# One interleaved cross-attention stage for prompt and samples, with column groups and earlier cache loads

## What was changed

The three stages become one, `Cross`. It has one instruction order per engine in which the work for prompt blocks and samples alternates.

- The 8 loads of cached keys are issued by ScalarE behind tile `first` of the queries, the 8 of cached values behind tile `first + 4`.
- The memory's keys are transposed and stored during the mixer's output tiles (`key_turn`, tiles 8 and 9 of the Gemm). The memory's values are transposed inside `Cross` and stored there.
- The cached keys are transposed in 16 half turns through two PSUM banks; ScalarE copies one bank, VectorE the other, each back into the half of the key buffer that has just been read.
- Scores of the samples: each head's matmuls write 32 PSUM rows of their own (`32 * h`), so four consecutive matmuls lie in four column groups of the array. The sample's query stands in a zeroed block of 32 columns. The values go the same way: 64 matmuls of 128 columns in place of 16 of 512, and the selection of the own head falls away.
- Scores of prompt blocks now share one pair of banks, results one bank.

Its core in the diff:

```diff
-class KvTurn(Turn):
...
-class CrossPrompt(Stage):
+def key_turn(k, tiles, i, m, layer, keys):
...
+    four = lambda b: b[:, 0:512]
+    turn = Turn(k, f"key_turn{layer}", [([(m.k_t[:, h, s * P:s * P + P], h * P) for h in range(4)], four, m.k_tok[:, s, :])
+                                        for s in range(2)], 6)
...
+    def store(act, n):
+        act.wait_ge(turn.free.s, turn.base + 2)
+        k.store(k.O["mem_k"][layer, 0].rearrange("(s p) h d -> p s (h d)", p=P), m.k_tok[:, :, :])
...
+    def turn_keys(pe):
+        pe.wait_ge(keys.normed_out.s, keys.base + 4)
+        turn.pe(pe)
+    follow(tiles, i, lambda dve, n: turn.dve(dve), lambda act, n: turn.act(act), turn_keys)
+    follow(tiles, i + 1, None, store)
...
+class Cross(Stage):
...
+        self.qz = k.small(f"xs_q{layer}", [P, 4, 256])
+        self.pz = k.small(f"xs_p{layer}", [P, 2, 4, 256])
+        self.ss, self.o = k.small(f"xs_s{layer}", [P, MEM]), k.small(f"xs_o{layer}", [P, P])
...
+    def load_keys(self, act, n):
+        k, m = self.k, self.m
+        for b in range(8):
+            act.dma_start(m.kc[b][:, :, :], k.A["cache_mem_k"][self.l, b].rearrange("(s p) h d -> p s (h d)", p=P))\
+               .then_inc(k.keys_here.s, 16)
...
+    def load_values(self, act, n):
+        k, m = self.k, self.m
+        for b in range(8):
+            act.dma_start(m.vc[b][:, :, :], k.A["cache_mem_v"][self.l, b].rearrange("(s p) h d -> p s (h d)", p=P))\
+               .then_inc(k.values_here.s, 16)
...
+    def pe_ring(self, pe, i):
+        if i >= 2:
+            pe.wait_ge((self.ring_dve if i % 2 else self.ring_act).s, 9 * self.l + i // 2)
+    def pe_keys(self, pe, i):
+        k, m, ps, b, a = self.k, self.m, self.k.ps, i // 2, i % 2
+        if i == 0:
+            pe.wait_ge(k.keys_here.s, 128 * (self.l + 1))
+        self.pe_ring(pe, i)
+        for h in range(2):
+            for s in range(2):
+                last = pe.transpose(ps[:, 5 + a, 256 * h + s * P:256 * h + s * P + P],
+                                    m.kc[b][:, s, (2 * a + h) * P:(2 * a + h) * P + P], k.c("ident"))
+        last.then_inc(self.ring.s, 1)
...
+    def key(self, b, h):
+        return self.m.kc[b][:, h % 2, 256 * (h // 2):256 * (h // 2) + 256]
+    def pe_sample_scores(self, pe):
+        ps, l = self.k.ps, self.l
+        pe.wait_ge(self.q_ready.s, l + 1)
+        pe.wait_ge(self.ring_act.s, 9 * l + 8)
+        pe.wait_ge(self.ring_dve.s, 9 * l + 8)
+        for b in range(8):
+            for h in range(4):
+                last = pe.matmul(ps[32 * h:32 * h + 32, 7, 0:MEM], self.qz[:, h, 32 * b:32 * b + 32], self.key(b, h),
+                                 start=b == 0, stop=b == 7)
+        last.then_inc(self.s_scores.s, 1)
...
+    def pe_sample_values(self, pe):
+        k, m, ps = self.k, self.m, self.k.ps
+        pe.wait_ge(k.values_here.s, 128 * (self.l + 1))
+        pe.wait_ge(self.s_pt.s, self.l + 1)
+        for b in range(8):
+            for s in range(2):
+                for h in range(4):
+                    last = pe.matmul(ps[32 * h:32 * h + 32, 7, 0:P], self.pz[:, s, h, 32 * b:32 * b + 32],
+                                     m.vc[b][:, s, h * P:h * P + P], start=b + s == 0, stop=b == 7 and s == 1)
+        last.then_inc(self.s_pv.s, 1)
...
-        k, m, ps = self.k, self.m, self.k.ps
         self.pe_scores(pe, 0)
+        for i in range(8):
+            self.pe_keys(pe, i)
         self.pe_scores(pe, 1)
...
+        for i in range(8, 12):
+            self.pe_keys(pe, i)
+        self.pe_turn(pe, 0)
+        for i in range(12, 16):
+            self.pe_keys(pe, i)
+        for s in range(2):
+            self.pe_memory(pe, s)
+        self.pe_scores(pe, 2)
+        self.pe_values(pe, 0)
+        self.pe_sample_scores(pe)
+        self.pe_turn(pe, 1)
+        self.pe_scores(pe, 3)
+        self.pe_values(pe, 1)
+        self.pe_sample_turn(pe)
+        self.pe_turn(pe, 2)
+        self.pe_values(pe, 2)
+        self.pe_sample_values(pe)
+        self.pe_turn(pe, 3)
+        self.pe_sample_out(pe)
+        self.pe_values(pe, 3)
...
+    def dve_sample_queries(self, dve):
+        k, m = self.k, self.m
+        k.dve_link(dve.memset(self.qz[:, :, :], 0.0))
+        dve.tensor_copy(self.qz[:, :, 0:256:33], m.q[:, :, SEQ:TOK]).then_inc(self.q_ready.s, 1)
+        dve.memset(self.pz[:, :, :, :], 0.0)
+    def dve_keys(self, dve, i):
+        self.ring_copied(dve, i)
+        dve.tensor_copy(self.m.kc[i // 2][:, :, 256:512], self.k.ps[:, 6, :].rearrange("p (h q) -> p h q", h=2))\
+           .then_inc(self.ring_dve.s, 1)
...
     k.small.reset(2080)
     buffers = [k.small(f"qk_{n}{l}", [P, TOK]) for n in ("sq", "rstd0", "rstd1")]
     keys = CrossNorm(k, tiles, 0, [(m.k_t[:, h, :], V_KN + l) for h in range(4)], buffers)
+    key_turn(k, tiles, 8, m, l, keys)
+    k.mid.reset()
+    m.kc = [k.mid(f"kc{l}{b}", [P, 2, 512]) for b in range(8)]
+    k.big.reset(k.big.size - 2 * DC * TOK * 4)
+    m.vc = [k.big(f"vc{l}{b}", [P, 2, 512]) for b in range(8)]
+    cross = Cross(k, m, l)
+    follow(tiles, first, None, cross.load_keys)
+    follow(tiles, first + 4, None, cross.load_values)
+    k.small.reset(2080 + 3 * TOK * 4)
     norm = NextNorm(k, V_XATT + DC * l, k.xc, (keys.rstd_ready, keys.base + 4))
...
-    s += [KvTurn(k, m, l), CrossPrompt(k, m, l), CrossSample(k, m, l)]
+    s.append(cross)
     w = k.A["mem_wo"][l]
```

More of the change, by code:

```diff
@@ L1725, in __init__ @@
[L1725 to L1729, removed]
+        (self.ring, self.ring_act, self.ring_dve, self.q_ready, self.s_scores, self.s_max, self.s_exps, self.s_probs,
+         self.s_turned, self.s_pt, self.s_pv, self.s_o, self.s_oturn) = k.xs_signals
+        self.n0, self.l, self.m = layer * NBLK, layer, m
@@ new lines, in pe_values @@
+    def pe_values(self, pe, n):
+        m, ps = self.m, self.k.ps
+        pe.wait_ge(self.pt_ready.s, self.n0 + n + 1)
+        if n:
+            pe.wait_ge(self.out.s, self.n0 + n)
+        else:
+            pe.wait_ge(self.ring_act.s, 9 * (self.l + 1))
+            pe.wait_ge(self.ring_dve.s, 9 * (self.l + 1))
+        for h in range(4):
+            for s in range(2):
+                last = pe.matmul(ps[:, 4, h * P:h * P + P], m.v_tok[:, s, h * P:h * P + P],
+                                 self.pt[:, h, s, :], start=s == 0, stop=s == 1)
+        last.then_inc(self.pv.s, 1)
@@ L1740, in pe, with pe_sample_out @@
+    def pe_sample_out(self, pe):
+        k, ps = self.k, self.k.ps
+        pe.wait_ge(self.s_o.s, self.l + 1)
+        pe.transpose(ps[:, 7, 0:P], self.o[:, :], k.c("ident")).then_inc(self.s_oturn.s, 1)
     def pe(self, pe):
-        k, m, ps = self.k, self.m, self.k.ps
         self.pe_scores(pe, 0)
+        for i in range(8):
+            self.pe_keys(pe, i)
         self.pe_scores(pe, 1)
[L1744 to L1760, removed]
@@ L1779, in dve @@
         self.dve_max(dve, 0)
+        self.dve_sample_queries(dve)
+        for i in range(1, 8, 2):
+            self.dve_keys(dve, i)
         self.dve_max(dve, 1)
         self.dve_probs(dve, 0)
[L1782 to L1790, removed]
+        for i in range(9, 16, 2):
+            self.dve_keys(dve, i)
@@ L1801, in act_exps, with act_turned @@
         ins.then_inc(self.exps.s, 1)
-    def act(self, act):
[L1804 to L1809, removed]
+    def act_turned(self, act, n):
+        ps = self.k.ps
+        act.wait_ge(self.turned.s, self.n0 + n + 1)
+        for a in range(2):
+            ins = act.activation(self.pt[:, 2 * a:2 * a + 2, :, :],
+                                 ps[:, 2 + a, :].rearrange("p (h s q) -> p h s q", h=2, s=2), ACT.Copy)
+        ins.then_inc(self.pt_ready.s, 1)
```

230 lines of the change are left out of this document (110 added, 120 removed).

## The program it belongs to

```python
def memory_kv(mem, g, wk, wv, k_norm):
    hm = rmsnorm(mem, g)
    k = rmsnorm((hm @ wk).reshape(bsz, mlen, MEM_HEADS, MEM_HEAD_DIM), k_norm)
    v = (hm @ wv).reshape(bsz, mlen, MEM_HEADS, MEM_HEAD_DIM)
    return k, v

def cross_attn(h, mk, mv, wq, q_norm, wo):
    q = rmsnorm((h @ wq).reshape(bsz, t, MEM_HEADS, MEM_HEAD_DIM), q_norm)
    s = jnp.einsum('bthd,bmhd->bhtm', q, mk) * (MEM_HEAD_DIM ** -0.5)
    p = jax.nn.softmax(s, axis=-1)
    o = jnp.einsum('bhtm,bmhd->bthd', p, mv).reshape(bsz, t, MEM_WIDTH)
    return o.astype(h.dtype) @ wo
```

## The kernel as it stood

| | before |
|---|---|
| median of 3 runs | 2067.34 us (2065.93 to 2068.23) |
| the profiled execution's own time | 2066.06 us |
| its span in the trace | 2064.3 us |
| PE busy | 1817.6 us (88%) |
| VectorE, ScalarE busy | 834.6 us (40%), 615.8 us (30%) |
| layer 0, last matmul of the query and value tiles to the first one of `wo` | 460.77 to 557.38 us |
| the same of layer 1 | 1560.95 to 1654.20 us |

### Its profile

How to read it: one execution, slowest core, us unless ns; L and a number is a source line. 1 busy time by engine, 2 the same in 40 slices (tenths; PEclk the granted TensorE clock), 3 DMA queues, 4 the chain that set the end, 5 groups by cost and what they waited for, 6 DMA issues and landing times.

```text
span 2064.3 us, 30998 instructions
## 1 busy us (share of the span) xinstructions
PE 1817.6 (88%) x13264; PEld 1668.7 (81%) x13264; DVE 834.6 (40%) x1195; ACT 615.8 (30%) x1054; POOL 589.6 (29%) x260
## 2 busy tenths in 40 slices
PE   6895786995999999999899977866896899999997
PEld 5894455994599999999899955755895499999997
DVE  4445366533152121226865244659653152111211
ACT  3234212442243232323341211315343243232311
POOL 2330000440044444443443300001341044444442
PEclk9997565997999999999999975668998999999999
DMA  4221002335043333333233212214136023333332
GB/s 119 74 81 43 21 24 41 93 90 186 5 124 94 91 94 91 95 91 82 75 94 87 72 50 65 59 41 133 57 98 214 1 84 92 93 93 92 92 94 81
DMA packets 294042, 170.61 MB, mean 83 GB/s; under 512 B 18839, under 2 KB 281159, under 8 KB 293754
## 3 DMA queue, kind: packets, MB, share of 16 engines
q1 hardware_dynamic: 253016, 123.85, 21.2%
q10 hardware_dynamic: 40890, 44.79, 7.1%
HBM read 155.91 MB, written 13.84 MB: 82 GB/s over the span
## 4 chain that ended last, share of the span: by engine, by line
PE 78%; DVE 11%; ACT 4%; ACTq 2%; issue 2%; DMA 1%; SPq 0%; POOL 0%; DVEq 0%
PE banks L377 21%; PE banks L379 20%; PE banks L378 20%; ACTq L1808 2%; PE banks L1859 2%; PE banks L864 1%; PE banks L1870 1%; ACT w_hi L427 1%; PE banks L1848 1%; PE banks L2384 1%; PE banks L2505 1%; ACT xa_s L1798 1%; PE banks L682 1%; PE banks L2464 1%; PE banks L1758 1%
## 5 line engine op out<-in xcount | busy, mean ns | idle before, releaser
L438 POOL TENSOR_TENSOR w_lo<-w_raw,w_hi 128x1024 fp32r<-128x1024 f32 (+2 forms) x256 | 589.4, 2303 | 1449.8 <-ACT w_hi L427 1449.7
L377 PE MATMUL banks<-xn_hi,w_hi 128*128 128x260 f32 (+1 forms) x1920 | 550.0, 286 | 15.9 <-issue 13.8
L379 PE MATMUL banks<-xn_hi,w_lo 128*128 128x260 f32 (+1 forms) x1920 | 545.3, 284 | 0.0
L378 PE MATMUL banks<-xn_lo,w_hi 128*128 128x260 f32 (+1 forms) x1920 | 543.5, 283 | 0.0
L427 ACT ACTIVATE w_hi<-w_raw 128x1024 fp32r<-128x1024 f32 (+2 forms) x256 | 253.1, 989 | 944.6 <-PE banks L379 915.8
L377 PEld LDWEIGHTS banks<-xn_hi,w_hi 128*128 128x128 f32 (+1 forms) x1920 | 361.3, 188 | 18.4 <-issue 14.5
L378 PEld LDWEIGHTS banks<-xn_lo,w_hi 128*128 128x128 f32 (+1 forms) x1920 | 361.1, 188 | 1.3
L379 PEld LDWEIGHTS banks<-xn_hi,w_lo 128*128 128x128 f32 (+1 forms) x1920 | 360.9, 188 | 0.7
L379 PE MATMUL banks<-hid_hi,w_lo 128*128 128x260 f32 x1024 | 289.4, 283 | 0.0
L377 PE MATMUL banks<-hid_hi,w_hi 128*128 128x260 f32 x1024 | 289.2, 282 | 0.0
L378 PE MATMUL banks<-hid_lo,w_hi 128*128 128x260 f32 x1024 | 288.4, 282 | 0.0
(11 more groups left out here) (477 smaller groups left out, 2602.1 us busy)
## 6 DMA issues: line engine op xcount, KB each, us to landing
w_raw<-in_ffn_w SPq DMA_DIRECT2D x128, 512.0 KB, 3.9
w_raw<-in_odd_w_in SPq DMA_DIRECT2D x36, 512.0 KB, 3.8
kc<-in_cache_mem_k ACTq DMA_DIRECT2D x16, 512.0 KB, 8.1
vc<-in_cache_mem_v ACTq DMA_DIRECT2D x16, 512.0 KB, 10.9
w_raw<-in_even_w_in SPq DMA_DIRECT2D x14, 512.0 KB, 3.8
w_raw<-in_odd_w_out SPq DMA_DIRECT2D x24, 256.0 KB, 2.7
w_raw<-in_mem_wk SPq DMA_DIRECT2D x8, 512.0 KB, 3.7
w_raw<-in_mem_wq SPq DMA_DIRECT2D x8, 512.0 KB, 3.7
```

The costliest lines, as they stand in the source:

```text
L377: pe.matmul(out, hi[:, kk, 0:m], r, start=kk == 0, stop=False)
L378: pe.matmul(out, hi[:, kk, 0:m], q, start=False, stop=False)
L379: last = pe.matmul(out, lo[:, kk, 0:m], r, start=False, stop=kk == nk - 1)
L438: pool.tensor_tensor(k.w_lo[n % RING][:, view[0], view[1]], k.w_raw[n % RING][:, view[0], view[1]], k.w_hi[n % RING][:, view[0], view[1]]. ...
```

## A guess before measuring

PE was taken as the bound, 78% of the span. Per layer, stage 63.1 plus Gemm 9.2 gives 72.3 us against 96.6 and 93.25: -45.2 in all, so 2022 us, range 1990 to 2062.

## On the chip

Faster: a run takes 2.8% less time than it did.

The changed kernel takes 2006.66 us (median of 4 runs, 2004.77 to 2007.47) against 2067.14; the ratio is 0.9721, with an interval of 0.9697 to 0.9745. The forecast was 2022, range 1990 to 2062.

What follows compares the result with a forecast made beforehand.

Steps and rivals of the forecast that it cites:

- Column groups: Samples' matmuls in the new stage: four groups run beside each other, scores 3.8 us and values 4.1 us.
- The first rival: Samples' matmuls: column groups take turns, scores 15.3 and values 16.4 us, 2070 in all, no gain; chance 0.08.
- The path of the stage: Longest chain of waits through the new cross-attention stage: 52.1 us at full clock, of which 30.1 is PE's.
- The steps a to g: Seven consecutive stretches of the new stage's longest path, from block 0's scores to the last values, 52.1 us together.
- The clock: New stage: PE's 30.1 us divided by a granted clock of 0.75, adding 10.0 us a layer.
- The second rival: New stage: clock stays at half throughout, +20.1 us a layer over the forecast, 2062; chance 0.09.
- Key loads: Gemm ahead of the stage: 6.12 us of issue on ScalarE, of which 2.5 us a layer come through.
- Value loads: Gemm's last value tiles: 6.12 us of issue on ScalarE, 4.25 coming through, plus 1.5 for a lower clock.
- The third rival: Cache loads: issues paced by transfers, 2041 at 10.8 us per eight, 2080 at the longest issue; chance 0.07.
- the sum: Both layers: stage 63.1 plus Gemm 9.2 makes 72.3 us, against 96.6 and 93.25, so -45.2 us in all.
- its 63.1: New stage per layer, in us: path of 52.1, +10.0 for the clock, and the fences.
- the first loss in the opening: Stage before the change: PE waits 16.74 us for first probabilities, as ScalarE issues 16 cache loads before its first exponential.

Runs made afterwards that it cites:

- the order experiments: Changed kernel with the samples' matmuls head by head: 2040.26 us, 0.9888 of the kernel before; with two heads alternating, then the other two: 2016.35 us, 0.9783.
- The kernel with the shorter waits: Three exchanges of instruction order in the stage's programs, on the kernel with both moves: 1969.68 us, 0.9536 of the kernel before; a replay had expected 6 us less.
- the second profile: The changed kernel itself run again, unedited, as baseline on another chip: 2005.25 us, 0.9710 of the kernel before.
- two experiments: Changed kernel with all 16 cache loads at the stage's start: 2004.83 us, 0.9725 of the kernel before; the same with samples' matmuls head by head: 2042.32 us, 0.989.
- The clears: Changed kernel with VectorE's two clears moved from the head of its stage program to later idle places: 1998.32 us, 0.9676 of the kernel before.
- both moves: Changed kernel with VectorE's clears later and the cached values' loads issued inside the stage: 1981.04 us, 0.9593 of the kernel before.

## Afterwards

### Why the prediction was right, point by point

It had the sign, the mechanism and most of the size: -45 forecast, -60.5 measured (-58.9 in the profiled executions). No step was turned round, but four terms were mis-sized.

- **Column groups: right.** 3.8 and 4.1 were forecast for scores and values, 3.66 and 4.74 measured (3.70 for the values at full clock). The forecast took 0.239 a record for 0.216; over a row of 64 that hardly shows. The first rival (groups take turns) is out by the order experiments. The Trainium skill, TensorE: Matmul & The Clock Gate, Part 3, lets weight loads overlap running matmuls only where row groups differ. The trace does not agree: while the samples' scores of layer 0 run, all over the same 128 rows, matmuls are in flight without a gap from 502.55 to 506.10, and weight loads are busy for 1.95 of these 3.55 us. The same part has 2.38 times for three column tiles, which lies between our 1.83 for two and 3.14 for four; the prediction left that row out when it read the page strictly.
- **The path of the stage: right in its terms.** The two waits that were named are there, 3.24 before VectorE's key copy (forecast 3.5) and 3.10 behind the scores of block 1 (3.1); the samples' softmax gap is 2.75. The steps a to g measure 9.3, 4.3, 5.9, 7.5, 9.9, 10.9 and 10.6 us in layer 0 against 7.05, 3.15, 6.0, 6.2, 10.6, 9.25 and 9.85 at full clock. No run has this stage at full clock throughout, so how much of the difference is clock is not shown step by step. The kernel with the shorter waits, whose programs differ, did run at full clock: 46.20 us with its fences, in both layers.
- **The clock: too dear.** PE's part was divided by 0.75; the granted clock was 0.84 and 0.85. By the same division that is 5.7 and 5.3 us in place of 10.0, and behind its first fence the stage took 58.3 and 57.1, 6.2 and 5.0 over the 52.1 of the path. The second rival (half clock throughout) is out.
- **Key loads: too dear.** 2.5 was charged. The eight key loads took 4.14 us in layer 0 and 5.57 in layer 1, not 6.12, and PE did not wait behind them in layer 0 at all in this profile; in layer 1 it waited 1.41 for the squares. Nor does ScalarE do nothing else while it issues, as the prediction had it: the issues began as the activation ahead of them did (431.64 and 453.69), so that 3.56 of 4.14 and 4.08 of 5.03 us were idle.
- **Value loads: the right total for partly another reason.** PE's wait ahead of the last value tile grew from 1.10 to 3.46, +2.4, where 4.25 was charged. The clock's share there came out in this profile: the tile took 4.56 in place of 2.98, +1.6 (charged 1.5). That is luck in part, as it took 5.46 in layer 1 and 3.06 in the second profile of layer 0. What the sum left at its old size is the fence: 3.52 and 2.51 in place of 0.85, because the weights of `wo`, issued beside and behind the values, landed in 8.0 us in place of 2.6; with the values moved away the fence was 0.84. The third rival saw a contention between loads and weights, but on the issues, which got shorter; it lay in the landing of the weights.
- **Stretches that nobody edited: not in the sum.** They gave 4.0 us, 3.3 of them in mixer and MLP between the two layers, where the same instructions fell into other half-clock stretches. Over the eleven kernels that were profiled beside the one of before, that stretch took 865.9 to 869.1 us, and 870.8 in the one profile of before. That all 3.3 come from the change is therefore not shown.

That the stage came so near to its 63.1 (61.86 and 59.57) is partly luck: the clock cost 4 to 5 us less than forecast, and the fence 1.7 to 2.7 more.

What was wrong in the argument, and not only in a size, is the first loss in the opening: that ScalarE's issues ahead of the exponentials were worth winning by loading everything early. In the interleaved stage that is worth nothing, as two experiments show, because the cost of the values' loads moved into the Gemm and the fence. With the keys early and the values issued in the stage, the loss was worth winning.

### What to carry to other kernels

Small stationary blocks can be put into column groups of their own, and consecutive matmuls must alternate between the groups: the same 64 records took 3.66 us so, and 11.50 group by group. A large load that is moved ahead must be charged twice, for its issue and for the weight stream that it delays; here the values' loads paid when they were put into an idle stretch of the issuing engine in which the weight stream rests. When a stage has several waits of some 3 us, shortening them can be worth more than their length, if the granted clock rises with it, as it did here from 0.97 and 0.87 to 1.00.

### What was not expected of the hardware

The shorter waits gave 11 us where the replay had 6. (The clears gave 7 where 4 to 5 were expected, which is hardly more than the spread of the runs, 1996 to 2000.5 us.) The windows above show the surplus as clock: the two stages are 4.3 and 8.1 us shorter than with both moves, while the time in which PE is not busy fell by only 3.2 and 2.5 us. The rest is the same instructions in less time, at a granted clock of 1.00 in place of 0.97 and 0.87. The profiled execution is the fastest of its five, but all five agree: their mean clock over the whole span is 0.919 to 0.922, against 0.913 to 0.918 in the five with both moves.

Which wait brings the clock down is open. The longest in the stage is 1.7 us here and was 3.1 with both moves. But the same wait of 3.10 behind block 1's scores goes either way. With both moves the 8 half-turn records behind it took 1.09 us and the turn of block 0 after them 1.04 in layer 0, full clock, but 1.34 and 1.91 in layer 1 of the same execution. In the changed kernel it is the other way round: 1.97 for those 8 records in layer 0, 1.09 in layer 1. That the clock stayed up because the waits are shorter is likely, since five executions agree; but the three exchanges were run only together, and which of them did it is not shown.
